# One softmax set per step instead of two in the attention loop of a two-layer decoder trunk

**Profile.** How to read it: one execution, slowest core, us unless ns; L and a number is a source line. 1 busy time by engine, 2 the same in 40 slices (tenths; PEclk the granted TensorE clock), 3 DMA queues, 4 the chain that set the end, 5 groups by cost and what they waited for, 6 DMA issues and landing times.

```text
span 1513.3 us, 18715 instructions
## 1 busy us (share of the span) xinstructions
PE 1446.6 (96%) x6873; PEld 1167.7 (77%) x6873; DVE 698.6 (46%) x1245; ACT 528.6 (35%) x931; POOL 244.6 (16%) x207
## 2 busy tenths in 40 slices
PE   5989999899999999999999989999999999999997
PEld 4767867577888888887788867787778888888886
DVE  4753557534343333323776467666343434333222
ACT  4233245534232332222235335545343323232221
POOL 2001802221111110101182100111121111111010
PEclk7999989799999999999988699998699999999999
DMA  7222310032333333332332210000032333333311
GB/s 200 77 73 80 97 57 1 0 98 74 97 95 97 96 102 115 95 90 64 95 98 84 84 43 1 1 2 2 14 97 80 94 96 95 96 106 115 95 57 56
DMA packets 203946, 114.15 MB, mean 75 GB/s; under 512 B 5712, under 2 KB 200528, under 8 KB 203760
## 3 DMA queue, kind: packets, MB, share of 16 engines
q1 hardware_dynamic: 203472, 113.03, 25.8%
q0 software_dynamic: 416, 0.35, 0.3%
HBM read 111.27 MB, written 2.10 MB: 75 GB/s over the span
## 4 chain that ended last, share of the span: by engine, by line
PE 87%; DVE 5%; ACT 4%; issue 2%; DMA 1%; SPq 0%; POOL 0%; DVEq 0%; ACTq 0%; POOLq 0%
PE acc L477 24%; PE acc L478 23%; PE acc L479 23%; PE acc L855 4%; PE aux L843 3%; PE aux L834 3%; ACT w_high L365 1%; DVE work L1296 1%; DVE w_low L376 1%; ACT score L1186 1%; DMA raw<-in_l_w_in_dram 1%; PE acc L648 1%; PE aux L779 1%; PE aux L628 1%; PE aux L598 1%
## 5 line engine op out<-in xcount | busy, mean ns | idle before, releaser
L376 DVE TENSOR_TENSOR w_low<-raw,w_high 128x1024 fp32r<-128x1024 f32 (+2 forms) x194 | 254.2, 1310 | 641.9 <-ACT w_high L365 641.7
L477 PE MATMUL acc<-y_high,w_high 128*128 128x512 f32 x1136 | 452.3, 398 | 18.3 <-DVE y_low L1219 13.5
L478 PE MATMUL acc<-y_low,w_high 128*128 128x512 f32 x1136 | 447.8, 394 | 0.0
L479 PE MATMUL acc<-y_high,w_low 128*128 128x512 f32 x1136 | 447.5, 394 | 0.0
L365 ACT ACTIVATE w_high<-raw 128x1024 fp32r<-128x1024 f32 (+2 forms) x194 | 214.4, 1105 | 444.1 <-PE acc L479 441.1
L477 PEld LDWEIGHTS acc<-y_high,w_high 128*128 128x128 f32 x1136 | 216.0, 190 | 71.6 <-issue 15.2
L478 PEld LDWEIGHTS acc<-y_low,w_high 128*128 128x128 f32 x1136 | 215.8, 190 | 46.9 <-issue 1.3
L479 PEld LDWEIGHTS acc<-y_high,w_low 128*128 128x128 f32 x1136 | 215.7, 190 | 47.1
L477 PE MATMUL acc<-ffn_high,w_high 128*128 128x512 f32 x352 | 139.1, 395 | 0.0
L479 PE MATMUL acc<-ffn_high,w_low 128*128 128x512 f32 x352 | 139.0, 395 | 0.0
L478 PE MATMUL acc<-ffn_low,w_high 128*128 128x512 f32 x352 | 139.0, 395 | 0.0
(11 more groups left out here) (240 smaller groups left out, 1495.8 us busy)
## 6 DMA issues: line engine op xcount, KB each, us to landing
raw<-in_l_w_in_dram SPq DMA_DIRECT2D x44, 512.0 KB, 3.7
raw<-in_l_w_gate_dram SPq DMA_DIRECT2D x44, 512.0 KB, 3.7
raw<-in_l_w_up_dram SPq DMA_DIRECT2D x44, 512.0 KB, 3.7
raw<-in_l_w_down_dram SPq DMA_DIRECT2D x32, 704.0 KB, 4.6
raw<-in_l_w_out_dram SPq DMA_DIRECT2D x16, 512.0 KB, 3.8
x_rows<-in_x_dram SPq DMA_DIRECT2D x4, 512.0 KB, 5.9
raw<-in_l_cmp_w_k_dram SPq DMA_DIRECT2D x4, 512.0 KB, 3.7
raw<-in_l_cmp_w_v_dram SPq DMA_DIRECT2D x4, 512.0 KB, 3.8
```

What stands on the lines that cost most here:

```text
L376: dve.tensor_tensor(dst, src, high.bitcast(F32), ALU.subtract).then_inc(S("split_low"), 1)
L477: pe.matmul(o, ah, bh, start=first, stop=False)
L478: pe.matmul(o, ah, bl, start=False, stop=False)
L479: return pe.matmul(o, al, bh, start=False, stop=last)
```

**Old kernel.**

| | before |
|---|---|
| device time, median of 3 (range) | 1508.06 us (1507.3 to 1515.09) |
| profiled execution: time, span | 1515.09 us, 1513.3 us |
| TensorE busy in the span | 1446.6 us (96%) |
| first to last score matmul | 894.4 to 1064.9 us |
| TensorE busy, 950 to 970 us, granted clock | 20.00 of 20.00 us, 1.00 |
| VectorE and ScalarE busy, 950 to 970 us | 12.43 and 10.35 us |
| granted clock, 1050 to 1070 us | 0.50 |

**Computes.**

```python
q, k_c, v_c, k_s, v_s, k_w, v_w, gate_pre = split_cols(y @ w_in, ODD_SPLITS)
...
# per block of queries: compressed branch o_c, then
_, idx = lax.top_k(score, n_sel)                   # 6 blocks of 64 keys
s_s = einsum('bqghd,bgqmd->bghqm', qr, k_g) * scale
p_s = softmax(where(mask_s, s_s, NEG_INF))
o_s = einsum('bghqm,bgqmd->bqghd', p_s, v_g)
s_w = einsum('bqghd,bkgd->bghqk', qr, kwin) * scale   # window of 256 keys
p_w = softmax(where(mask_w, s_w, NEG_INF))
o_w = einsum('bghqk,bkgd->bqghd', p_w, vwin)
return g[..., 0:1] * o_c + g[..., 1:2] * o_s + g[..., 2:3] * o_w
```

**Patch.** Each of the three engines' loops goes over one set a step. TensorE's order becomes: scores of n, transposes of n-3, sums of n-5. The wait of a score matmul on the maxima becomes n - 1, that is, the maximum of the set that last had its bank. ScalarE and VectorE copy the probabilities of n-3 after the exponential or the maximum of n. The work that is done at the loop's beginning (`cmp_sum`, `cmp_turn`, `cmp_out`) and beside it (`select_step`, `batch_out`) keeps its place by set. Buffers, banks and sizes stay.

```diff
--- before.py
+++ after.py
@@ -826,7 +826,7 @@
                 keys = set_keys(i, win)
                 a = slice(64 * (h % 2), 64 * (h % 2) + 64)
                 if n >= 2:
-                    pe.wait_ge(S("s_max"), n // 2 * 2)
+                    pe.wait_ge(S("s_max"), n - 1)
                 else:
                     pe.wait_ge(S("c_masked"), TT)
                 k = (kwd if win else ksd)[a, (h // 4) * T + keys.start:(h // 4) * T + keys.stop]
@@ -857,20 +857,18 @@
                 mm.then_inc(S("s_sum"), 1)
 
             pe.wait_ge(S("dup_done"), 4)
-            for n in range(0, NSETS + 6, 2):
+            for n in range(NSETS + 5):
                 if n < NSETS:
                     set_scores(n)
-                    set_scores(n + 1)
                 if n == 0:
                     cmp_sum(2)
                     cmp_turn(3)
+                if n == 1:
                     cmp_sum(3)
-                for m in (n - 4, n - 3):
-                    if 0 <= m < NSETS:
-                        set_turn(m)
-                for m in (n - 6, n - 5):
-                    if m >= 0:
-                        set_sum(m)
+                if 3 <= n < NSETS + 3:
+                    set_turn(n - 3)
+                if n >= 5:
+                    set_sum(n - 5)
 
             for q in range(8):
                 i, half = TT - 1 - q // 2, q % 2
@@ -1174,23 +1172,20 @@
 
             cmp_take(3)
 
-            for n in range(0, NSETS + 4, 2):
-                for m in (n, n + 1):
-                    if m >= NSETS:
-                        break
-                    i, win, h = set_of(m)
+            for n in range(NSETS + 3):
+                if n < NSETS:
+                    i, win, h = set_of(n)
                     w = set_tiles(i, win) * P
-                    act.wait_ge(S("s_max"), m + 1)
-                    if m >= 16 and m % 8 == 0:
-                        act.wait_ge(S("s_coef"), m // 8 - 1)
-                    act.activation(sr[m % 4][:, 0:w], sr[m % 4][:, 0:w], ACT.Exp, scale=-1.0,
-                                   bias=nmx[:, m % 16:m % 16 + 1], accum_out=rsum[:, m % 16:m % 16 + 1])\
+                    act.wait_ge(S("s_max"), n + 1)
+                    if n >= 16 and n % 8 == 0:
+                        act.wait_ge(S("s_coef"), n // 8 - 1)
+                    act.activation(sr[n % 4][:, 0:w], sr[n % 4][:, 0:w], ACT.Exp, scale=-1.0,
+                                   bias=nmx[:, n % 16:n % 16 + 1], accum_out=rsum[:, n % 16:n % 16 + 1])\
                        .then_inc(S("s_exp"), 1)
-                for m in (n - 4, n - 3):
-                    if m >= 0 and on_act(m):
-                        if m == 0:
-                            act.wait_ge(S("c_sum"), 2 * TT)
-                        take_probs(act, m)
+                if n >= 3 and on_act(n - 3):
+                    if n == 3:
+                        act.wait_ge(S("c_sum"), 2 * TT)
+                    take_probs(act, n - 3)
             for q in range(8):
                 i, half = TT - 1 - q // 2, q % 2
                 act.wait_ge(S("o_turned"), q + 1)
@@ -1743,18 +1738,15 @@
                                   coef[:, c:c + 8].unsqueeze(2).to_broadcast([P, 8, HD]), ALU.mult)\
                    .then_inc(bank_free(tile), 1)
 
-            for n in range(0, NSETS + 8, 2):
+            for n in range(NSETS + 7):
                 if n < NSETS:
                     set_max(n)
-                    set_max(n + 1)
-                if n == 0:
-                    cmp_out(2)
-                    cmp_out(3)
-                elif n < 34:
-                    select_step(n // 2 - 1)
-                for m in (n - 4, n - 3):
-                    if 0 <= m < NSETS and not on_act(m):
-                        take_probs(dve, m)
+                if n < 2:
+                    cmp_out(2 + n)
+                elif n < 34 and n % 2:
+                    select_step((n - 2) // 2)
+                if 3 <= n < NSETS + 3 and not on_act(n - 3):
+                    take_probs(dve, n - 3)
                 if n >= 14 and (n - 14) % 8 == 0:
                     batch_out((n - 14) // 8)
             for q in range(8):
```

**Forecast.** The prediction took TensorE to bound the loop. Streaming of 32 us plus about half of 13 us fixed, the rest cancelling, was written as +36 us, 1544 us, 8 in 10 between 1526 and 1558.

**After the run.** Change in run time: +2.5%.

| | before | changed |
|---|---|---|
| device time, median of 5 runs | 1507.3 us | 1544.38 us |
| ratio, 95% interval | | 1.0246 (1.0216 to 1.0277) |
| first score matmul to the start of the last step's scores, profiled execution | 894.4 to 1064.5 us: 170.1 us | 881.5 to 1093.0 us: 211.4 us |
| from there to the end | 448.8 us | 445.1 us |

A forecast was written before the change was run, and what follows sets the result against it.

The forecast's parts named there:

- TensorE bounds the loop: In the loop, a pair of three-tile sets takes 2.95 us back to back on TensorE; shorter waits buy little.
- Streaming paid twice: Unpaired score matmuls in the loop each stream alone: 152 pair-tiles times 0.21 us, 32 us.
- The fixed 0.21 us of a pair doubles: Fixed part of the loop's scores: at most 64 pairs times 0.21, 13 us; about half expected, weight loads hiding behind sums.
- Savings and the half clock cancel: Some microseconds regained at sets of one or two tiles offset costlier streaming of the last sets at half clock.
- The sum: The forecast's total for the whole kernel: +36 us, giving 1544 us.
- The strongest way to no slowdown: Transposes' weight loads idle 32.6 us: if true waits, removing them pays for streaming, about 1508 us; within 0.5% given 0.06.

**Why the prediction was right.**

It forecast 1544 us, 36 us slower than before; the changed kernel took 1544.38 us, 37.1 us slower (ratio 1.0246, 1.0216 to 1.0277).

The main cause is the one it named: two score matmuls that had run side by side now run one after the other, and the time with scores running rose from 52.6 to 101.9 us. Each score matmul contracts over 64 rows and uses one half of TensorE's array; two neighbouring heads, one on each half, ran at the same time. The change puts transposes and sums, which use all 128 rows, between them. With three key tiles the scores of two sets took 0.85 us before; now those of one take 0.84 us. Putting the pairs back into the changed kernel, with the wait that belongs to them and nothing else, brought the time to 1505.77 us (ratio 1.0008 to the kernel before). Keeping the old order but giving both neighbours the same row half made their scores 1.48 us instead of 0.85 and the kernel 1528.51 us, against 1506.98 us for the kernel before, measured beside it.

The Trainium skill, page "TensorE: Matmul & The Clock Gate", section "Why this matters for your kernels", states that matmuls with a short contraction run at the same time when each lies in a row group of its own. The trace agrees: two sets in 0.85 us side by side, 1.48 us on one half.

Point by point:

- TensorE bounds the loop: right. It was busy for 164.0 of 171 us before the change and 211.63 of 212 after it, so waits could buy little: the 7.0 us of idle time in the loop before were all there was to win.
- Streaming paid twice, 0.21 us for each pair of tiles, 152 of them, 32 us: right in size. The 526 ns that the prediction took for a record of 384 columns is the mean over four widths; those of 384 columns alone have 535 ns, which changes nothing. The cost of a lone set fits 0.21 us a tile and 0.21 fixed: 0.42, 0.63, 0.84 and 1.05 us for one to four tiles.
- The fixed 0.21 us of a pair doubles, but about half of it hides behind the sums, 6.5 us: this term was mis-sized. It doubles in full, 64 times 0.21, 13 us: 0.84 us for one set is the whole 0.85 us of the pair. Nothing of it hid behind the sums: in the changed kernel the weight load of one set's scores began at 961.92 us, together with its matmul, when the sums ended (961.99 us). Nor did the weight loads of the transposes begin under the scores; they stood idle for 0.55 us in each step. With both scores of the old loop on one row half, where they still follow each other directly, a pair pays it once: 1.48 us is four records at 0.32 and about 0.2.
- Savings and the half clock cancel: mis-sized too, in the other direction. TensorE's idle time fell by 6.6 us, and the stretch behind the loop was 3.7 us shorter in the traces. Of that, 2.0 us is the end of the loop, where the new order leaves two sets fewer behind the last scores; the rest has no cause shown. TensorE's busy time in the loop rose by 47.6 us: 45 for the scores by the pieces above, at full clock, and what is left, some 2 us, for transposes, sums and the half clock together. Less 6.6 and 3.7 that makes 37 us.
- The sum: 32 and 6.5 make 38.5 us, not the 36 that the prediction wrote down, so its own terms gave 1546.6 us. The misses of the two terms above had opposite signs and mostly cancel, so the total came close with the slip and without it; that closeness is luck, while the 32 us of streaming, the largest term, is not.
- The strongest way to no slowdown, that the idle weight loads of the transposes (32.6 us before) were true waits for the exponentials: it fell. That idle time rose to 52.5 us while TensorE's matmul side stood idle for 0.4 us. In the step looked at, the exponential had ended some 4 us before, and the weight loads began when the scores were nearly through: the time is that of the scores, under the name of the last semaphore.

The Trainium skill, page "TensorEngine Tiling (Array Packing)", Key Properties, states that changing the tiling mode drains TensorE, while tiles of one mode work independently. That would make the fixed part a price of each passage from full rows to half rows and back. The runs agree in so far as it is paid once for each group of scores (0.21 us), whether the group is one set or two; that it is a drain was not shown by itself.

**What to carry to other kernels.**

Two matmuls with a contraction of 64 rows that stand next to each other in TensorE's queue, one on each row half, cost as much as one (0.85 us against 0.84 here); before a finer interleave, look in the timeline for records of one line that start together, and keep such pairs together. Idle time of the weight loads that is put down to another engine need not be a wait: here 52.5 us of it stood beside 0.4 us of gaps on the matmul side, so look for the gap first. And read the granted clock of the loop with every reorder: parting the scores around six transposes, with all else as it was, cost over 200 us, as the clock fell to 0.50 on top of the lost overlap.

**What was not expected of the hardware.**

With the scores of two sets parted by their step's transposes (six at three tiles a set), in the old loop of two sets a step, the granted clock fell to 0.50 (1.2 GHz) within the first steps. It stayed there for 360 us in which TensorE was busy all the time; a three-tile pair took 7.37 us and the kernel 1709.96 us, against 1505.07 us for the kernel before on the same chip. It came back once the next projection ran: 0.92 of full speed from 1280 to 1300 us. The changed kernel has nearly the same pieces in another order (one score, three transposes, six sums) and kept the full clock up to its last sets. Pauses of TensorE alone don't explain the fall: it was busy for 8.94 of 10 us where the clock fell, and for 7.38 of 10 us from 895 to 905 us in the kernel before, at a clock of 1.00. What does is open.

The granted clock ahead of the loop, where all these kernels have the same instructions, also differed between the profiled executions, 0.90 to 0.97 from 200 to 400 us, and the loop's start lay between 881.4 and 898.7 us; loops are therefore compared here from their own first score matmul on.
